# Hybrid decoder trunk on eight cores: two more weight groups split on GpSimd, joined scores, bf16 fillers, and one low half per boundary moved

## What was changed

- The groups of POOL_HIS, of which GpSimd makes both halves, are now 13 to 16 instead of 13 and 14. GpSimd's order in the attention changes: group 12's low half comes two heads earlier, and the halves of 13 and the high half of 14 are made between the masks of the last heads.
- w_idx is loaded ahead of xT for each of the first 8 chunks.
- z, the scores of the stick-breaking heads, is issued for two heads at once, alternating between the upper and lower 64 rows, and ahead of the transposes that stood between the two.
- The fillers are bf16 products of 512 columns in three lots of 8, 8 and 4, the second behind the squares and the third behind the first quarter of the next input, instead of 14 f32 products of 128 columns in one lot.
- At boundaries 1 and 2 VectorE stops one low half earlier and makes it behind the boundary's chain.

```diff
@@ -76,11 +76,11 @@

 SLOT_OF = [0, 1, 2, 3, 8, 9, 10, 11, 2] + [(3, 0, 1, 2, 4, 5, 6, 7)[g % 8] for g in range(GROUPS - 9)]
 LAST_KB = G_KB + 1
-POOL_HIS = (G_F0, G_F0 + 1)
+POOL_HIS = (G_F0, G_F0 + 1, G_F0 + 2, G_F0 + 3)
 AHEAD = 8
 LEAD = 4
 BOUNDARY_AHEAD = 2
-WARM = 14
+FILL = (8, 8, 4)

 def stage_uses(g):
@@ -323,7 +323,7 @@
     def pool_los(self, pool, a, b):

         for g in range(a, b):
-            if g in POOL_HIS:
+            if g in POOL_HIS[2:]:
                 self.split_hi(pool, g, True)
             self.split_lo(pool, True, g)

@@ -400,8 +400,8 @@
             @block.sync
             def _(sp):
                 for k in range(KD):
+                    sp.dma_start(self.w_idx[:, k, :], io["w_idx"][:, k, :]).then_inc(self.idx_landed[k], 16)
                     sp.dma_start(self.xT[:, k, :], io["xT"][k]).then_inc(self.x_landed[k], 16)
-                    sp.dma_start(self.w_idx[:, k, :], io["w_idx"][:, k, :]).then_inc(self.idx_landed[k], 16)
                 for g in range(GROUPS):
                     self.load(sp, g)
                     if g == G_VA:
@@ -515,10 +515,18 @@
                     pool.wait_ge(q["qa_lo"], i + 1)
                 for h in range(0, HEADS, 2):
                     soft_mask(h)
+                    if h == HEADS - 2:
+                        self.split_hi(pool, G_F0, True)
+                        self.split_hi(pool, G_F0 + 1, True)
                     soft_mask(h + 1)
                     a_mask(h)
+                    if h == HEADS - 2:
+                        self.pool_los(pool, G_F0, G_F0 + 1)
                     a_mask(h + 1)
-                    self.pool_los(pool, G_WO + h // 2, G_WO + h // 2 + 1)
+                    if h < HEADS - 2:
+                        self.pool_los(pool, G_WO + h // 2, G_WO + h // 2 + 1)
+                    if h == HEADS - 4:
+                        self.pool_los(pool, G_WO + 3, G_WO + 4)
                 sums = itertools.count(1)

                 def plus(v, more):
@@ -542,13 +550,13 @@
                     plus(self.stat(2 * b + 1, 0), EPS)
                     to_rstd(self.stat(2 * b + 1, 0), self.stat(2 * b + 1, 3), "rstd_ready")

-                self.pool_los(pool, G_WO + 4, G_WO + 6)
+                self.pool_los(pool, G_F0 + 1, G_F0 + 4)
                 pool.wait_ge(q["gain_landed"], 64)
                 pool.wait_ge(q["own_landed"], 16)
                 pool.wait_ge(q["pv_done"], HEADS)
                 pool.tensor_tensor(self.h_gain[:, :], self.h[:, :], self.gain[PRE[0]][:, :], ALU.mult
                                    ).then_inc(q["h_gain_ready"], 1)
-                self.pool_los(pool, G_WO + 6, G_F0 + 14)
+                self.pool_los(pool, G_F0 + 4, G_F0 + 14)
                 y_rstd(0)
                 h_rstd(0)

@@ -732,22 +740,23 @@
                                                g, k * 256 + m % 2 * P, k == 0, k == KD - 1)
                     ins.then_inc(used if m % 2 and c else q["kb_ready"], 1)

-                def z(h):
-                    m, e = h // 2, h % 2
+                def z(m):
+
+
                     pe.wait_ge(q["kb_copied"], 2 * m + 2)
-                    if h == 0:
+                    if m:
+                        pe.wait_ge(q["sub_done"], 2 * m)
+                    else:
                         pe.wait_ge(q["va_copied"], NT)
-                        pe.wait_ge(q["q_copied"], 1)
-                    elif h == 1:
+                        pe.wait_ge(q["v_copied"], NT)
                         pe.wait_ge(q["q_copied"], 2)
-                        pe.wait_ge(q["v_copied"], NT)
-                    else:
-                        pe.wait_ge(q["sub_done"], h - 1)
-                    rows = slice(HD * e, HD * (e + 1))
                     for c in range(2):
-                        ins = pe.matmul(self.ps[:, 2 + 2 * e + c, :], self.qb[rows, m, :],
-                                        self.kb[rows, m, c * HALF:(c + 1) * HALF], start=True, stop=True)
-                    ins.then_inc(q["z_ready"], 1)
+                        for e in range(2):
+                            rows = slice(HD * e, HD * (e + 1))
+                            ins = pe.matmul(self.ps[:, 2 + 2 * e + c, :], self.qb[rows, m, :],
+                                            self.kb[rows, m, c * HALF:(c + 1) * HALF], start=True, stop=True)
+                            if c:
+                                ins.then_inc(q["z_ready"], 1)

                 def turn(n, c):

@@ -825,11 +834,9 @@
                         turn(2 * m - 2, 0)
                     if m >= 2:
                         pv(2 * m - 3)
-                    z(2 * m)
+                    z(m)
                     if m:
                         turn(2 * m - 2, 1)
-                    z(2 * m + 1)
-                    if m:
                         turn(2 * m - 1, 0)
                         pv(2 * m - 2)
                 turn(HEADS - 3, 1)
@@ -934,18 +941,26 @@
                         return self.ffT[:, k // 2, k % 2, :], self.ffT[:, k // 2, 2 + k % 2, :]
                     return chunk

-                def keep_warm():
-
-
-                    for _ in range(WARM):
-                        pe.matmul(self.ps[:, 1, 0:P], self.ones[:, :], self.ident[:, :], start=True, stop=True)
+                def filler(n):
+
+                    moving = self.vis[:, 0:HALF // 2].bitcast(BF16)
+                    for _ in range(n):
+                        pe.matmul(self.ps[:, 1, :], self.ident_bf[:, :], moving, start=True, stop=True)
+
+                def keep_warm(b):
+
+                    filler(FILL[0])
+                    pe.wait_ge(q["y_squared"], 2 * b + 2)
+                    filler(FILL[1])
+                    pe.wait_ge(q["hg_done"], QUARTERS * b + 1)
+                    filler(FILL[2])

                 turn_feat(0, 2)
                 out_rows(0, G_WO, 4, lambda k: feat_chunk(0, k, FEAT_ORDER[0]),
                          lambda i: turn_feat(0, 3) if i == 2 else None)
-                keep_warm()
+                keep_warm(0)
                 out_rows(1, G_D0, NFB, ff_chunk(0), ffn(0, G_F0, 1))
-                keep_warm()
+                keep_warm(1)

                 def turn_uv(j):
@@ -978,7 +993,7 @@
                     return self.uvT[:, k // 4, k % 4, :], self.uvT[:, k // 4, 4 + k % 4, :]

                 out_rows(2, G_GO, 8, uv_chunk, lambda i: turn_uv(i + 1) if i in (1, 2) else None)
-                keep_warm()
+                keep_warm(2)
                 out_rows(3, G_D1, NFB, ff_chunk(1), ffn(1, G_F1, 3))

             @block.scalar
@@ -1526,7 +1541,7 @@
                 ffn(0, G_F0)
                 self.los(dve, G_D0 + 6)
                 gain_h(1)
-                self.los(dve, G_GV + BOUNDARY_AHEAD)
+                self.los(dve, G_GV + 1)
                 boundary(1, G_GV - 1, G_GV + BOUNDARY_AHEAD)
                 for n in range(4):
                     dve.wait_ge(q["gelu_done"], n + 1)
@@ -1573,7 +1588,7 @@
                 uv_lo(3)
                 self.los(dve, G_GO + LEAD + 1)
                 gain_h(2)
-                self.los(dve, G_F1 + BOUNDARY_AHEAD)
+                self.los(dve, G_F1 + 1)
                 boundary(2, G_F1 - 1, G_F1 + BOUNDARY_AHEAD)
                 ffn(1, G_F1)
                 self.los(dve, GROUPS)
```

## The computation

```python
for layer in range(2):
    g = norm_gains[layer]                         # 4 gains of 1024
    a = rms_norm(h, g[0])
    if layer == 0:
        qa, ka, va, qi, ki, wi, qb, kb, vb = split(a @ w_in_even)
        ya = dsa_attention(...)                   # indexer scores, top 256 keys, softmax, 8 heads
        # stick breaking, 8 heads of 64:
        z = einsum('bqhd,bshd->bhqs', qb, kb) * 64 ** -0.5
        log_fail = where(strict, log_sigmoid(-z), 0)
        after = cumsum(log_fail, reverse=True) - log_fail
        yb = exp(log_sigmoid(z) + after) @ vb
        y = concat([ya, yb]) @ w_out_even         # 1024 x 1024
    else:
        u, v = split(gelu(a @ w_in_odd))          # 1024 x 4096
        y = (u * spatial_mix(layer_norm(v))) @ w_out_odd
    h = h + rms_norm(y, g[1])                     # boundary 0, boundary 2
    gate, up = split(rms_norm(h, g[2]) @ w_ffn_in[layer])
    h = h + rms_norm((silu(gate) * up) @ w_ffn_out[layer], g[3])   # boundary 1, boundary 3
```

## Where the time went without the edit

| what | before |
|---|---|
| device time, median of 3 (lowest to highest) | 518.26 us (517.12 to 519.12) |
| the profiled execution's own time | 516.95 us |
| its span, slowest core | 515.2 us |
| PE / DVE / ACT / POOL busy | 465.1 / 434.8 / 335.4 / 115.4 us |
| DMA moved | 122.00 MB, mean 237 GB/s |
| low halves on DVE (L300), 91 | 203.5 us, 2269 ns each |
| high halves on ACT (L294), 101 | 188.1 us, 1890 ns each |
| bf16 product of 512 columns (L335), mean | 386 ns, pipelined |
| PE's largest waits, in total | POOL w_idx L457 10.8, DVE lo_tok L1418 7.2, DVE w_lo L300 5.5, DVE aT L1372 5.3 us |

### Its profile

How to read it: one execution, slowest core, us unless ns; L and a number is a source line. 1 busy time by engine, 2 the same in 40 slices (tenths; PEclk the granted TensorE clock), 3 DMA queues, 4 the chain that set the end, 5 groups by cost and what they waited for, 6 DMA issues and landing times.

```text
span 515.2 us, 7369 instructions; the slowest of 8 cores (512.2 to 515.2 us)
## 1 busy us (share of the span) xinstructions
PE 465.1 (90%) x2904; PEld 242.3 (47%) x2904; DVE 434.8 (84%) x500; ACT 335.4 (65%) x357; POOL 115.4 (22%) x88
## 2 busy tenths in 40 slices
PE   1999999997999679989999999699978989999995
PEld 0555555843444356654444433444543444444442
DVE  1957999968788899697869997889997987999993
ACT  4954652464453669868467765779758677878961
POOL 3820794752130359022000000210000101000000
PEclk9999999999699989999999999899998989999999
DMA  7967853020211204998999999989989999999951
GB/s 217 336 204 247 284 199 130 3 92 1 83 36 46 83 5 173 294 292 301 246 328 343 343 342 346 351 263 323 325 283 329 341 345 351 334 336 331 343 204 41
DMA packets 19633, 122.00 MB, mean 237 GB/s; under 512 B 2448, under 2 KB 3600, under 8 KB 6160
## 3 DMA queue, kind: packets, MB, share of 16 engines
q1 hardware_dynamic: 19456, 121.54, 71.1%
q10 hardware_dynamic: 144, 0.00, 0.0%
HBM read 120.88 MB, written 0.52 MB: 236 GB/s over the span
## 4 chain that ended last, share of the span: by engine, by line
PE 49%; DVE 28%; ACT 10%; DMA 8%; issue 4%; POOL 1%; DVEq 0%; POOLq 0%; SPq 0%; ACTq 0%
DVE w_lo L300 14%; PE ps L333 7%; PE ps L335 7%; PE ps L334 7%; DMA w_stage<-weights 6%; ACT w_hi L294 5%; PE ps L582 3%; DVE cum L1364 3%; PE ps L748 2%; PE ps L340 2%; PE ps L342 2%; PE ps L341 2%; PE ps L648 2%; PE ps L646 2%; PE ps L644 2%
## 5 line engine op out<-in xcount | busy, mean ns | idle before, releaser
L300 DVE TENSOR_TENSOR w_lo<-w_stage,w_hi 128x2048 bf16<-128x2048 f32 (+1 forms) x91 | 203.5, 2269 | 22.2 <-ACT w_hi L294 21.8
L294 ACT ACTIVATE w_hi<-w_stage 128x2048 bf16<-128x2048 f32 (+1 forms) x101 | 188.1, 1890 | 22.0 <-DMA w_stage<-weights 21.9
L333 PE MATMUL ps<-w_hi,featT 128*128 128x512 bf16 x256 | 98.8, 386 | 4.5 <-issue 1.6
L335 PE MATMUL ps<-w_hi,featT 128*128 128x512 bf16 x256 | 98.9, 386 | 0.0
L334 PE MATMUL ps<-w_lo,featT 128*128 128x512 bf16 x256 | 98.7, 386 | 0.0
L534 POOL TENSOR_SCALAR small<-small 128x1 f32<-128x1 f32 x4 | 5.5, 1364 | 223.9 <-ACT junk L1162 223.9
L300 POOL TENSOR_TENSOR w_lo<-w_stage,w_hi 128x2048 bf16<-128x2048 f32 x12 | 49.1, 4093 | 18.2 <-ACT w_hi L294 18.0
L333 PEld LDWEIGHTS ps<-w_hi,featT 128*128 128x128 bf16 x256 | 25.4, 99 | 34.4 <-issue 3.7
L1304 DVE TENSOR_SCALAR_CACHE_REDUCE junk<-score,small 128x1024 bf16<-128x1024 f32 x31 | 39.6, 1278 | 1.0
L335 PEld LDWEIGHTS ps<-w_hi,featT 128*128 128x128 bf16 x256 | 25.4, 99 | 31.3 <-issue 1.9
L334 PEld LDWEIGHTS ps<-w_lo,featT 128*128 128x128 bf16 x256 | 25.4, 99 | 27.1 <-issue 1.3
(11 more groups left out here) (206 smaller groups left out, 877.0 us busy)
## 6 DMA issues: line engine op xcount, KB each, us to landing
w_stage<-weights SPq DMA_DIRECT2D x102, 1024.0 KB, 10.5
xT<-xT SPq DMA_DIRECT2D x8, 512.0 KB, 10.1
gain<-gains SPq DMA_DIRECT2D x7, 512.0 KB, 10.3
w_idx<-w_idx SPq DMA_DIRECT2D x8, 194.0 KB, 9.5
sw<-spatial_w SPq DMA_DIRECT2D x1, 1024.0 KB, 10.6
v_gain<-v_rows SPq DMA_DIRECT2D x1, 1024.0 KB, 13.1
v_bias<-v_rows SPq DMA_DIRECT2D x1, 1024.0 KB, 14.7
vis<-hidden SPq DMA_DIRECT2D x1, 512.0 KB, 19.3
```

What stands on the lines that cost most here:

```text
L294: eng.activation(hi, src, ACT.Copy).then_inc(self.hi_done, 1)
L300: eng.tensor_tensor(self.w_lo[SLOT_OF[g]][:, a:b], self.stage[STAGE_OF[g]][:, a:b], self.w_hi[SLOT_OF[g]][:, a:b], ALU.subtract).then_inc( ...
L333: pe.matmul(out, x_hi, hi, start=first, stop=False)
L335: return pe.matmul(out, x_lo, hi, start=False, stop=last)
```

## Measured

New time over old: 1.0078, so slower.

The changed kernel takes 521.6 us (median, 520.99 us the lowest) beside 517.8 us for the kernel before, on the same chip: ratio 1.0078, 95% interval 1.0057 to 1.0099. It is slower by 0.8%, where 1.7% faster was forecast. In some executions, whatever the kernel, the cores of one die or of both ran at a lower granted clock, and the ratios leave these out: one of the changed kernel's four, nine of the experiments' 39.

What follows compares the result with a forecast made beforehand. Behind 200 us TensorE was taken as nearly the limit (70.59 of 72 us busy), the weight stream close behind. Gains 1.2 + 1.5 + 1.0 + 1.6 + 1.1 + 3.5 = 9.9 us, about 1 back: 518.3 - 8.9 = 509.4 us, range 504 to 515.

Steps and rivals of the forecast that it cites:

- The step that failed first: GpSimd's two extra groups, in the attention: staging buffers free some 10 us sooner, paying for the moved low halves; counted as nothing.
- The second step that failed: At boundaries 1 and 2, VectorE's low half moved behind the chain: 1.6 and 1.1 us less, about 1 us back.
- The third: Behind boundaries 0, 1 and 2, new fillers end some 8 slow products each: 1.7 us each, 5 in all, 3.5 counted.
- The start: At kernel start, TensorE waits 10.76 us for scaled w_idx; loading w_idx first saves 1.2 us.
- The joined scores: In the scores, two heads joined take about as long as one (3.36 and 3.77 us before); 1.5 us counted.
- Boundary 0: At boundary 0, two of VectorE's four low halves go to GpSimd, made before, so the squares come sooner: 1.0 us.
- The rival named in the prediction: Second half: weight stream limits, boundary gains are waited off, TensorE stalls 2.3 us twice; about 518 us (within 0.5%: 0.08).

## Looking back

### Why the prediction was wrong

**The main cause.** The change holds two losses of about 3.5 us each (uncertain by about 1.5 us). The prediction priced the one, GpSimd's added work, at nothing, and counted the other, the low half that VectorE makes behind the boundary instead of ahead of it, as a net gain of 1.7 us: 2.7 won and 1 given back. With GpSimd's work put back alone the ratio to the kernel before fell from 1.0078 to 1.0010; with VectorE's low half put back alone it fell to 1.0008; with both put back it was 0.9915 (0.9896 to 0.9934), that is 513.7 us. So the rest of the change (the first loads, the joined scores, the new fillers) makes the kernel 0.85% faster, and these two parts together cost 1.6%.

**The step that failed first: GpSimd's two extra groups, for which the prediction counted nothing.** It took GpSimd's idle time in the attention as free and looked only at staging buffers. GpSimd and VectorE keep each other waiting there. A mask operation of VectorE took 4.97 us instead of 1.22 while a low half ran on GpSimd, and was back at 1.23 us with that work put back. GpSimd's own operations were stretched too, two high halves to 5.72 us from 3.8 and a low half to 6.10 from 4.1. The masks of the heads, small GpSimd operations that the transposes wait for, stood behind them: as the mean of 8 cores the last one came 30.5 us after the scan of head 5, beside 24.2 us before and 24.8 with GpSimd's work put back; and TensorE, on the slowest core, waited 4.8 us for such masks, beside 2.7 with the work put back and 4.4 before. The end of the attention took 47.6 us instead of 41.8 (mean of 8 cores), and 42.4 with GpSimd's work put back. When the low half that met the mask operation was moved away, into the place of another that went behind the last mask, the stretch came to 45.3 us and the kernel gained 1.3 us: the loss is the sum of several collisions.

The operations that suffered read two tensors from SBUF; a subtraction that reads one from PSUM and one from SBUF still took 0.68 us beside a low half on GpSimd. This is what the Trainium skill states in SBUF — State Buffer, Who interferes with whom: "A DVE instruction with two SBUF inputs contends with a GpSimd instruction that reads SBUF". There the Trainium skill calls it an exclusive lock. By that rule one waits for the other's whole instruction, and the trace agrees: the mask operation, 1.22 us long alone, ended 1.09 us after GpSimd's low half. The trace goes further where VectorE's instructions stand close together: a one-number GpSimd operation waited not for one of them but for three in a row, 5.42 us (below).

The kernel before had the same collisions in small: in it one mask operation took 2.23 us beside GpSimd's low half of 4.08. And its boundaries showed them as well: a one-element GpSimd operation of 1.74 us under a low half of VectorE, which the prediction itself quoted, and read only as a delay at that place. That reading was right: it was 0.22 us there in the changed kernel. The same rule was not carried to the attention.

**The second step that failed: the low half moved behind the chain at boundaries 1 and 2 gives 1.6 and 1.1 us, and about 1 us comes back.** The gains of boundary 1, where its chain begins, did come 1.7 us sooner after the first gate of the block ahead of it (86.3 us instead of 88.0, and 88.2 with the low half put back). But behind a boundary TensorE's transposes are not the only end: VectorE also forms the new h, whose root the next gates need, and it does so behind its row of low halves. That row grew from three to four at boundary 2 (6.69 to 8.89 us), and the new h came 16.0 us behind the gains instead of 14.0, and 12.9 with the low half put back; at boundary 1 it was 15.2 us, 14.6 before and 13.0 with it put back. From the first gate behind it to the last gains every kernel took the same 75.9 us, so what the new h loses there is lost at the end. Forming the new h one low half sooner did not mend it: it came 2.2 us earlier, but GpSimd's step of the root then took 5.42 us under VectorE's low halves, at either boundary, and the kernel took 521.9 and 522.9 us. The order with three low halves, then h, then the moved one last was thus no better; an order that leaves GpSimd a gap was not tried.

**The third: the new fillers end the slow products behind three boundaries, counted at 3.5 us.** The slow products were removed where forecast: at boundary 1 the first products are shown with 0.38 us instead of 0.63, at the full clock, where in the kernel before eleven products on core 5 (four to nine on the others) followed each other at 0.43 us instead of 0.22, some 2.3 us in all. But TensorE then waited for others: at boundary 1 0.9 us for the moved low half, and at boundary 0 2.0 us for a copy of ScalarE that stands behind two high halves of 3.71 us. There the clock fell after all, behind that stop, later than before. With the old fillers back the kernel's ratio was 1.0059 (1.0037 to 1.0081), so the new ones save nothing that can be seen in the changed kernel.

What they are worth shows once the low half is back ahead of the chain, and it is not TensorE's time directly. In the kernel before, the slow products made TensorE's last transposes late, then ScalarE's copy of them, then its next high half, for which VectorE waited in the middle of its row of low halves: 2.18 us on core 5 at boundary 1. At boundary 2 six of eight cores had seven slow products and this wait (1.35 us), and the two cores without slow products didn't wait. With the new fillers and the low half back no core waited at boundary 2 and one of eight at boundary 1, and the new h came 13.0 and 12.9 us behind the gains instead of 14.6 and 14.0: 1.5 and 1.1 us, out of 5 that were priced and 3.5 that were counted. In the changed kernel this gain doesn't show, as its row of four low halves is the later end with either kind of filler (15.2 us at boundary 1 with both; at boundary 2 15.4 with the old and 16.0 with the new). Behind boundary 0 nothing was gained: the stretch was 14.8 us before, where seven of eight cores had five to seven slow products, and 14.8 with GpSimd's work put back, where none had and TensorE stood for 2.1 us or more behind ScalarE's copy instead. No run has the old fillers with both parts put back, so these 2.6 us are read from the stretches, not measured as a ratio.

**What was right.** The start: TensorE began at 7.7 us instead of 10.8 and 1.6 us of it stayed, where 1.2 was forecast; in the experiments, which start alike, it was 0.6 to 1.3. The joined scores: one piece of 3.68 us for 3.36 and 3.77, and 1.8 us less up to the scan of head 5, where 1.5 was forecast. Boundary 0: 1.9 us less up to its gains, where 1.0 was forecast, but the stretch behind it took 2.0 us more. Of these, 0.8 us came on every core (15.6 us instead of 14.8). The rest came on six of eight cores, where eight products behind TensorE's 2 us stop ran at the slow pace, some 1.7 us. With GpSimd's work put back the stop was as long (2.1 to 2.3 us), and no core had slow products behind it; with the low half put back as well four of eight cores had them (16.5 us). So the clock's fall behind that stop is not explained by the stop's length, and its cause stays open.

**The rival named in the prediction,** a limit by the stream of weights, is not what set the time: between 228 and 300 us the DMA engines moved 267 GB/s at 84% busy, less than before (312 at 98%), in a kernel that was slower, and 304 GB/s at 95% with both parts put back, in one that was faster.

### What to carry to other kernels

Before work goes to GpSimd's idle time, look at what VectorE does in that time: here GpSimd's halves and VectorE's operations with two inputs in SBUF did not overlap, and small GpSimd operations that others wait for come late by the whole length of what holds them up (5.42 us for an operation of 0.22 to 0.28). When an item of work is moved behind a chain, list every consumer behind it in that engine's order and not only the one that the chain was named for; here the second one, the new h, set the end. Two parts of a change can also hide each other: the fillers' gain was there only without the moved low half. And find the mark from which the time to the end is the same in all kernels (here the first gate of the last block): only what moves that mark counts.

### What was not expected of the hardware

- A GpSimd operation on one number for each partition takes 0.22 to 0.28 us when alone and took 5.42 us under three low halves of VectorE in a row. VectorE's next instruction followed the last at once each time, and GpSimd did not get in between them; where VectorE paused for 0.82 us, as in the changed kernel, it took 1.01 us.
- The first products of two heads on the upper and lower 64 rows ran together in the kernel before already where nothing stood between them: eight records in 2.06 us for the first two heads at the full clock, as in the joined form (1.99 us). What the joining removed is the separation by the transpose between the two.
